# The second layer's combination of two attention maps, in pieces of 768 columns

**Profile.** One profiled execution on the slowest core, in us unless ns is written; L12 is line 12 of the kernel. 1 busy time (PEld: TensorE's weight loads), 2 busy tenths in 40 slices (PEclk: granted clock), 3 DMA queues, 4 the chain that ended last, 5 costly groups with the idle time before them and its releaser, 6 DMA issues.

```text
span 2671.1 us, 70133 instructions; the slowest of 8 cores (2660.5 to 2671.1 us)
## 1 busy us (share of the span) xinstructions
PE 2565.6 (96%) x25152; PEld 1777.7 (67%) x25152; DVE 1511.9 (57%) x3583; ACT 1264.2 (47%) x3273; POOL 389.7 (15%) x715
## 2 busy tenths in 40 slices
PE   7899999999999999899999999999999999989998
PEld 4577777777777777454466666767676757585443
DVE  2544444444444444466647576767576667665766
ACT  0465555555555556353325444444454545456221
POOL 2000000000000000000103232323232324222100
PEclk9999999999999999999999999999999999999999
DMA  9232222222222227898634545545445554557552
GB/s 152 49 66 51 50 49 49 49 51 49 49 50 50 49 52 132 239 233 235 156 55 74 82 76 85 81 81 83 83 76 91 75 91 76 90 110 201 196 191 79
DMA packets 328963, 256.27 MB, mean 96 GB/s; under 512 B 237104, under 2 KB 269744, under 8 KB 323760
## 3 DMA queue, kind: packets, MB, share of 16 engines
q1 hardware_dynamic: 281840, 157.24, 24.2%
q0 software_dynamic: 46784, 94.55, 23.4%
HBM read 239.81 MB, written 49.15 MB: 108 GB/s over the span
## 4 chain that ended last, share of the span: by engine, by line
PE 88%; issue 3%; DVE 3%; ACT 3%; DMA 2%; POOL 1%; DVEq 0%; another core or an unknown queue 0%; ACTq 0%; POOLq 0%; SPq 0%
PE pb L1372 27%; PE pb L1369 26%; PE pb L1432 16%; PE pb L1405 5%; PE pb L1391 4%; PE pb L1470 4%; PE pb L1449 3%; ACT M L1628 1%; PE pb L1442 1%; PE pb L1341 1%; PE pb L1339 1%; DMA A<-xs 1%; DVE M L1726 1%; DMA B<-M 0%; DMA M<-x 0%
## 5 line engine op out<-in xcount | busy, mean ns | idle before, releaser
L1583 ACT ACTIVATE M<-pb,M 128x256 bf16<-128x256 f32 (+1 forms) x1152 | 520.3, 462 | 385.9 <-PE pb L1391 351.4
L1369 PE MATMUL pb<-B,M 128*128 128x512 bf16 x1848 | 501.2, 384 | 7.3 <-DVE M L1805 4.7
L1372 PE MATMUL pb<-M,B 128*128 128x128 bf16 x7392 | 503.5, 219 | 2.3 <-DVE M L1846 2.0
L1372 PEld LDWEIGHTS pb<-M,B 128*128 128x128 bf16 x7392 | 446.1, 98 | 14.4 <-issue 2.9
L1372 PE MATMUL pb<-M,A 128*128 128x128 bf16 x6304 | 441.0, 219 | 4.4 <-DVE M L1717 1.9
L1369 PE MATMUL pb<-A,M 128*128 128x512 bf16 x1576 | 422.0, 379 | 8.0 <-DVE M L1726 8.0
L1372 PEld LDWEIGHTS pb<-M,A 128*128 128x128 bf16 x6304 | 383.4, 98 | 18.5 <-issue 5.3
L1717 DVE TENSOR_TENSOR M<-pb,M 128x512 bf16<-128x512 f32 x244 | 168.2, 690 | 274.0 <-PE pb L1369 212.4
L1405 PE MATMUL pb<-M 128*128 128x129 bf16 x2176 | 311.5, 220 | 4.6 <-DVE M L1774 3.7
L1391 PE MATMUL pb<-M 128*128 128x256 bf16 (+1 forms) x1152 | 306.9, 267 | 2.0 <-ACT M L1583 1.3
L1628 ACT ACTIVATE M<-pb 128x512 bf16<-128x512 f32 (+3 forms) x512 | 263.2, 529 | 40.9 <-PE pb L1449 36.4
(11 more groups left out here) (148 smaller groups left out, 2866.6 us busy)
## 6 DMA issues: line engine op xcount, KB each, us to landing
M<-w1s POOLq DMA_DIRECT2D x128, 256.0 KB, 4.9
M<-w0s POOLq DMA_DIRECT2D x30, 1024.0 KB, 10.3
M<-x SPq DMA_DIRECT2D x15, 1024.0 KB, 6.1
x1d<-M SPq DMA_DIRECT2D x30, 512.0 KB, 4.0
gtd<-M SPq DMA_DIRECT2D x238, 64.0 KB, 1.8
M<-x1d SPq DMA_DIRECT2D x10, 1024.0 KB, 7.1
y<-M SPq DMA_DIRECT2D x20, 512.0 KB, 5.8
B<-w1o POOLq DMA_DIRECT2D x4, 2048.0 KB, 30.9
```

The lines of the kernel that those rows point to most:

```text
L1369: ins = e.matmul(pb[b][:, :], lhsT=Wk.ap[:, kc * 128:kc * 128 + 128], rhs=X.ap[:, kc * 512:kc * 512 + 512], start=(first and kc == 0), sto ...
L1372: ins = e.matmul(pb[b][:, kk * 128:(kk + 1) * 128], lhsT=X.ap[:, kc * 512 + kk * 128:kc * 512 + kk * 128 + 128], rhs=Wk.ap[:, kc * 128:kc ...
L1583: e.activation(out=Pt[t % NP].ap[:, 0:w], in_=pb[s][:, 0:w], func=AF.Exp, bias=bsel[u % 2].ap[:, j * 8 + I:j * 8 + I + 1], scale=SCALE).th ...
```

**Old kernel.**

| what | before |
|---|---|
| median of 3 runs | 2674.42 us (2671.13 to 2734.99) |
| the profiled execution's own time | 2672.68 us |
| its span, slowest core | 2671.1 us (cores: 2660.5 to 2671.1) |
| granted TensorE clock, mean of a core | 0.989 to 0.993 |
| TensorE (PE) busy | 2565.6 us, 96% |
| VectorE (DVE) busy | 1511.9 us, 57%, 3583 instructions |
| ScalarE (ACT) busy | 1264.2 us, 47% |
| combinations, L1899 | 128 instructions, 173.0 us busy, mean 1351 ns |
| share of PE in the chain that ended last | 88% |

**Reference program.**

```python
proj = h @ w_in
q, k, v, z = jnp.split(proj, [BRANCH, 2 * BRANCH, 3 * BRANCH], axis=-1)
q = q.reshape(B, S, DIFF_HEADS, 2, HEAD_DIM)   # two query maps per head
k = k.reshape(B, S, DIFF_HEADS, 2, HEAD_DIM)
v = v.reshape(B, S, DIFF_HEADS, DIFF_VDIM)     # 256 wide
...
for i in range(S // Q_BLOCK):                  # 16 blocks of 128 queries
    q0 = i * Q_BLOCK
    kl = q0 + Q_BLOCK
    s = einsum('bqhmd,bkhmd->bhmqk', q[:, q0:kl], k[:, :kl]) * scale + bias
    s = jnp.where(mask, s, -jnp.inf)
    p = jax.nn.softmax(s, axis=-1)             # (B, H, 2, Q, kl)
    a = p[:, :, 0] - lam * p[:, :, 1]
    outs.append(einsum('bhqk,bkhe->bqhe', a.astype(v.dtype), v[:, :kl]))
...
o = o * rsqrt(mean(o * o) + RMS_EPS) * subln_g * (1 - lambda_init)
return (o * jax.nn.silu(z)) @ w_out
```

**Change tried.** The combination of a block is put into VectorE's list as pieces of at most 768 columns. Where there is more than one, the next is put in when the scheduler's time has moved by 1500 ns, so other work of VectorE's list can stand between. The row ratio and what follows the combination (the transpose and the release of the ring) are unchanged, but are put into the lists with the last piece; `self.ready`, from which the product with the values may be planned, is still counted from the start.

```diff
@@ -33,6 +33,7 @@
 WSL = 14336
 RING = 17408
 PV_LAG = 10000
+MAPW = 768
 
 
 PROD = {1: (0, 0), 2: (1, 2), 3: (6, 3), 4: (3, 6), 5: (4, 4), 6: (5, 5), 7: (2, 1)}
@@ -912,8 +913,17 @@
                 W.add(dve, "rowrec", u, i)
                 W.add(dve, "ratio", u, i)
                 W.add(pool, "ssq", u, i)
-                W.add(dve, "map", u, i)
                 self.half = False
+                self.cuts = [(lo, min(lo + MAPW, self.w)) for lo in range(0, self.w, MAPW)]
+                self.part(0)
+
+            def part(self, n):
+                u, i = self.u, self.i
+                W.add(dve, "map", u, i, n)
+                if n + 1 < len(self.cuts):
+                    sc.after(1500, lambda: self.part(n + 1))
+                    return
+                T["map", u, i] = T["map", u, i, n]
                 if u == ND - 1:
                     self.ready = None
                     sc.after(4000, self.turn)
@@ -1880,7 +1890,7 @@
                                            in1=Et[u % 2].ap[:, 256 - n:256], op0=ALU.mult, op1=ALU.mult,
                                            accum_out=B.st.ap[:, c:c + 1]).then_inc(sems["mapped"], 1)
                 elif kind in ("rowsum", "rowrec", "ratio", "map"):
-                    u, i = a
+                    u, i = a[:2]
                     B = blocks[u, i]
                     s, w, k = B.st.ap, B.w, B.nch
                     s0, s1 = (s[:, 10:11], s[:, 11:12]) if k else (s[:, 4:5], s[:, 9:10])
@@ -1896,7 +1906,8 @@
                         ins = e.scalar_tensor_tensor(out=s[:, 15:16], in0=s0, scalar=neglam, in1=s[:, 14:15], op0=ALU.mult, op1=ALU.mult)
                     else:
                         on.wait_ge(("ratio", u, i))
-                        ins = e.scalar_tensor_tensor(out=B.p.ap[:, 0:w], in0=B.p.ap[:, w:2 * w], scalar=s[:, 15:16], in1=B.p.ap[:, 0:w],
+                        lo, hi = B.cuts[a[2]]
+                        ins = e.scalar_tensor_tensor(out=B.p.ap[:, lo:hi], in0=B.p.ap[:, w + lo:w + hi], scalar=s[:, 15:16], in1=B.p.ap[:, lo:hi],
                                                      op0=ALU.mult, op1=ALU.add)
                     ins.then_inc(sems["mapped"], 1)
                 elif kind == "gmul1":
```

**Outcome.** Run time went up by 2.2%.

| what | before | after |
|---|---|---|
| median of all runs | 2673.14 us (4 runs) | 2855.16 us (4 runs: 2730.89, 2731.39, 2978.93, 2992.75) |
| ratio of the comparison | | 1.0217, 95% interval 1.0198 to 1.0237 |
| span of the profiled execution, slowest core | 2671.1 us | 2729.4 us |
| mean granted TensorE clock of that core | 0.989 | 0.986 |

What follows compares the result with a forecast made beforehand. The prediction took TensorE as the bound and summed 2674.4 us before, less 5.5 us of bank waits won, plus 2 us given back, to 2671 us, in a range of 2659 to 2683 us.

Steps and rivals of the forecast that it cites:

- TensorE is the bound: From about 1390 to 2464 us, TensorE sets the time: busy 191.9 us of the 200 from 1800 to 2000 us.
- VectorE's additional time lies off the path: In the combinations, 112 more instructions cost VectorE at most 22 us, where it has over 300 us idle.
- 4 to 7 us of bank waits: Between 1300 and 2400 us, shorter combinations remove perhaps a quarter of TensorE's 21.0 us of waits for VectorE.
- some 1 to 3 us in all: Cost given back in long blocks: the ring is held longer, so the order of scores moves a little.
- the 10 us from the start of a combination to its first product: Planned gap before the first product of weights and values; claimed to allow for 3 + 3.4 us.
- The way to the other side: TensorE waits about 1.5 us in each of some 40 long blocks, 60 us, giving 2734 us; chance 0.02.

**Why the prediction was wrong.**

The forecast was 2671 us, in a range of 2659 to 2683, with the time within 2% of before; the kernel takes 2731 us, 2.2% more (1.0198 to 1.0237). The main cause is the later release of the ring, the room in SBUF that holds the exponentials of the blocks in work. The change plans it with the last piece, 1.5 or 3 us later. The next block's scores then find no room and fall behind in the planned order, until a barrier before the next head's query projections forces them in one burst, where TensorE waits for ScalarE's exponentials. Shown by two kernels: with the release alone made later and no combination cut the kernel took 2712.28 us (+39 us), and with the change kept but the release put back it took 2681.91 us (ratio 1.0038, +10 us, where the change costs 58). In the six heads that carry the attention of the one before, about 14 us are lost in the forced stretches before the change, 36 us after it, 35 us with the later release alone, and 14 us with the release put back.

The second cause is that the transposes come late for the products with the values. In the same six heads the time lost before value products outside the forced stretches grew by 21 us. It grew by 8 us with the release put back and by nothing with the later release alone, so most of it needs both together.

Point by point:

- That TensorE is the bound and VectorE's additional time lies off the path was right. At most 22 us of work were named, 20.1 us were measured in the combinations (193.1 - 173.0 us), and with all the pieces but no planned time between them the kernel took 2676.22 us, ratio 1.0010 (0.9999 to 1.0022). The Trainium skill, "VectorE: DVE Perf Modes", section "The TRN2 errata — SBUF-src ops pay a fixed extra latency per instruction", says that a single large tile pays the fixed latency once and many small tiles each pay it. The trace agrees: 20.1 us over 112 more instructions is 0.18 us each.
- That the pieces would win 4 to 7 us of bank waits was right in size, and half right as a mechanism. The wait of the projections for the sum that reads their bank fell from 10.6 to 4.7 us, both in the changed kernel and with the release put back. But it is not the shorter instruction that wins it: with the pieces back to back the wait was 12.1 us. Only with planned time between them can other work stand between. It was worth less than what was given back.
- That the later release of the ring would move the order of the scores "some 1 to 3 us in all" is the step that failed. It was a guess, next to a delay of 1.5 or 3 us for one block, while the ring is shared by all blocks and a barrier stands behind it. Every long block holds its half of the room longer, the next block's scores can't be put in, and the delays add up until the next head's query projections force what is left: 19 scores a head are put in at the barriers in place of 6. Measured, this alone cost 39 us: 28 us from head 0 to head 7, and 9.5 us after that.
- That the 10 us from the start of a combination to its first product would hold a delay of 3 us and a transpose of 3.4 us is a second step that failed, and it failed for products planned on time. In each of the heads 0 to 5 TensorE waited 2.4 to 2.5 us for the block of 1792 columns. In head 3 it took 6.2 us from the start of the first piece to the end of the last, 1.9 us until the transpose was issued behind two others, and 4.1 us from the issue to the product, 12.2 us in all; TensorE was there after 9.8 us. The forecast counted the planned delay and the transpose, and neither the other work on VectorE nor the queue. Twelve waits for transposes in the changed kernel make 30.3 us. Two of them, 6.4 us, are at barriers, and only one of these, 5.5 us, is of a product that the barrier started before its 10 us were over. With the release put back there were nine, 14.5 us; with the release alone late there were two, 4.2 us.
- The way to the other side was named, transposed maps and scores late by the longer hold of the ring, at 2734 us; that is within 3 us of what was measured. The closeness is luck: it counted waits of 1.5 us in some 40 long blocks, and there were twelve waits for transposes and the burst. It was given a chance of 0.02. It deserved more, because the code shows both the `ring.find` test and the barrier, and a delay of at most 3 us a block tripled the scores that a barrier forces.

How the 58 us add up in the two traces: TensorE's idle time in the second layer's attention grew by 36 us (57 to 93 us: value products +30, scores of far keys +7, of near keys +3, projections -3), and its recorded busy time by 21 us (2565.6 to 2586.6 us) for the same 25152 matmuls. Those 21 us hold the lower clock and waits too short to show. A score's matmul of 512 columns is recorded as 0.38 us while such matmuls start 0.22 us apart, so up to 0.16 us of a wait looks busy. The clock's part is at most 9 us ((1 - 0.986) x 2729 = 38 against (1 - 0.989) x 2671 = 29 us). The stretch of head 7's key projections, in which the changed kernel waits 5.49 and 3.96 us for transposes, shows it against the same stretch in the kernel before, with a granted clock of 0.87 against 0.96 (a mean of the two levels, 1 for 2.4 GHz and 0.5 for 1.2 GHz). Changed kernel, then the kernel before (us, busy time of PE, weight loads, VectorE, ScalarE and GpSimd, granted clock, DMA share, GB/s):

```profile
2337.00:2393.00 56.00, 44.78 (x218) 23.13 (x217) 24.41 (x57) 19.77 (x66) 7.95 (x19) 0.87 0.47 74
```

```profile
2292.00:2332.00 40.00, 38.33 (x203) 19.41 (x202) 23.10 (x51) 17.91 (x61) 7.40 (x17) 0.96 0.65 91
```

This stretch alone is 16 us longer. The Trainium skill, "TensorE: Matmul & The Clock Gate", section "HAM oscillation — how this bites in real kernels", describes the same pattern, waits for a DMA after which the next matmuls start at the lower clock; by its accounting a throttled stretch costs half its length. The trace agrees in kind: a clock of 0.87 over 56 us with the two waits, 0.96 over 40 us without them.

What stays open: how the 16 us from head 7's first projection on split. They lie in its query and key projections, which carry the attention of head 6: the key projections take 39.7 us before, 56.2 in the changed kernel, 48.6 with the later release alone and 51.9 with the release put back. From there on the later release alone costs 9.5 us in all and the late pieces with the old release 7.9 us. The sum, 17.4 us, is close, but no kernel took either away in that head only. The benefit of pieces with planned time between them but no late follow-up wasn't measured either, since a transpose can't be planned before its last piece. What the release of a buffer does through anything but the order of the scores was not tried apart.

**What to carry to other kernels.**

When work is cut into pieces spaced over a plan, look at what is counted from the last piece: the release of a buffer moved by 1.5 to 3 us cost 39 us by itself, because a barrier turned the delay into a burst with no projections between the scores. Price such a delay by counting what is left over at the next barrier, not by the delay of one block. Keep the planned release where it was and let the real wait guard it: that gave back 48 of the 58 us with one edited line. And time an allowance by where the work lands in each engine's list: a planned delay of 3 us became 6.2 us on VectorE and 1.9 us more in the DMA queue.

**What the runs showed that had not been expected.**

With the same lists on TensorE and on the DMA queue, a kernel with whole combinations and late transposes and releases was 25 us slower than the one with pieces (2755.73 against 2731 us). So the gain from the pieces on VectorE, forecast at 4 to 7 us, can be larger in such an order. About 10 us of it are idle time before projections (28.2 against 18.6 us) and 4 us before value products (40.2 against 36.4 us). At most 14 of the 25 us can be the granted clock, 0.981 against 0.986. That small waits were paid a second time through the clock is a reading of these figures; no run shows it apart.
